# Weight units of a DMA-fed encoder layer loaded in two halves, on two queues

**Profiler page.** How to read it: one execution, slowest core, us unless ns; L and a number is a source line. 1 busy time by engine, 2 the same in 40 slices (tenths; PEclk the granted TensorE clock), 3 DMA queues, 4 the chain that set the end, 5 groups by cost and what they waited for, 6 DMA issues and landing times.

```text
span 777.1 us, 7906 instructions; the slowest of 8 cores (772.0 to 777.1 us)
## 1 busy us (share of the span) xinstructions
PE 610.1 (79%) x2850; PEld 311.2 (40%) x2850; DVE 353.7 (46%) x1029; ACT 159.0 (20%) x423; POOL 205.8 (26%) x138
## 2 busy tenths in 40 slices
PE   3999988888899999978866756434257799999775
PEld 1544533333356655423323545333245333543211
DVE  3011010021012110003366999999999986385321
ACT  0110110103112111001210899610392000000001
POOL 3000000000000000000051638949366874334310
PEclk9899999999999999999976657755558999999999
DMA  8999999999999999999999999999989999999995
GB/s 254 335 335 340 337 341 338 337 340 339 338 338 338 339 338 338 342 339 339 337 309 333 325 331 336 331 332 330 334 296 321 325 332 334 329 331 330 331 337 170
DMA packets 37195, 254.11 MB, mean 327 GB/s; under 512 B 5692, under 2 KB 5948, under 8 KB 6579
## 3 DMA queue, kind: packets, MB, share of 16 engines
q1 hardware_dynamic: 18436, 131.86, 50.3%
q0 software_dynamic: 18576, 121.48, 46.9%
q10 hardware_dynamic: 144, 0.26, 0.2%
HBM read 265.81 MB, written 0.52 MB: 343 GB/s over the span
## 4 chain that ended last, share of the span: by engine, by line
PE 35%; DMA 30%; DVE 20%; issue 11%; ACT 3%; POOL 1%; SPq 0%; POOLq 0%; ACTq 0%; DVEq 0%
DMA w_raw<-weights 15%; PE ps_g L1139 9%; DMA raw_slots<-peer_v,v_idx 9%; DVE raw_slots L1035 9%; PE ps_g L1125 8%; PE ps_g L1408 6%; DMA raw_slots<-peer_u,idx 3%; DVE z_slot L1035 3%; DMA hgd_slot<-peer_v,v_idx 3%; PE ps_t L1149 2%; PE ps_x L1199 2%; PE ps_s L1179 2%; DVE ps_x L843 1%; PE ps_t L1350 1%; ACT ob L573 1%
## 5 line engine op out<-in xcount | busy, mean ns | idle before, releaser
L1139 PE MATMUL ps_g<-w_raw,op 128*64 128x512 f32 x512 | 126.7, 621 | 26.4 <-DMA w_raw<-weights 25.2
L367 POOL DMA_INDIRECT z_slot<-peer_u,idx x18 | 34.6, 1921 | 393.8 <-DVE idx L757 373.8
L1035 DVE SCALAR_TENSOR_TENSOR raw_slots<-raw_slots,n 128x2048 f32<-128x2048 f32 x41 | 93.0, 2287 | 4.7 <-DMA raw_slots<-peer_u,idx 4.6
L1408 PE MATMUL ps_g<-raw_slots,foldc 128*64 128x512 f32 x320 | 74.9, 601 | 8.8 <-DMA raw_slots<-peer_v,v_idx 8.7
L367 POOL DMA_INDIRECT raw_slots<-peer_u,idx x41 | 73.9, 1802 | 25.6 <-DVE raw_slots L1035 14.9
L1125 PE MATMUL ps_g<-w_raw,xg 128*128 128x512 f32 x128 | 60.5, 634 | 12.7 <-DMA w_raw<-weights 12.7
L1139 PEld LDWEIGHTS ps_g<-w_raw,op 128*64 128x64 f32 x512 | 33.9, 139 | 87.4 <-issue 53.7
L379 POOL DMA_INDIRECT raw_slots<-peer_v,v_idx x39 | 49.0, 1258 | 42.2 <-PE ps_g L1408 30.5
L1149 PEld LDWEIGHTS ps_t<-cst,ysb 128*128 128x128 f32 x304 | 38.4, 198 | 33.2 <-issue 30.8
L634 DVE TENSOR_TENSOR h<-h,ps_t 128x256 f32<-128x256 f32 x8 | 3.4, 422 | 103.7 <-PE ps_t L1149 103.7
L1339 PE MATMUL ps_x<-use_tab,oat 128*128 128x128 f32 x128 | 25.9, 373 | 28.7 <-DVE ps_x L843 17.1
(11 more groups left out here) (272 smaller groups left out, 831.6 us busy)
## 6 DMA issues: line engine op xcount, KB each, us to landing
w_raw<-weights SPq DMA_DIRECT2D x120, 1024.0 KB, 34.3
memf<-mem_f SPq DMA_DIRECT2D x1, 2048.0 KB, 36.8
x_fm<-x_win SPq DMA_DIRECT2D x1, 1024.0 KB, 7.9
poolw<-pool_w SPq DMA_DIRECT2D x1, 1024.0 KB
keyf<-keys SPq DMA_DIRECT2D x1, 1024.0 KB, 30.8
raw_slots<-peer_u,idx POOLq DMA_INDIRECT x41
raw_slots<-peer_v,v_idx POOLq DMA_INDIRECT x39
z_slot<-peer_u,idx POOLq DMA_INDIRECT x18
```

Source lines behind the costliest of these rows:

```text
L367: pool.indirect_dma_start(slot[n % SLOTS], None, peer_u, bass.IndirectOffsetOnAxis(ap=idx[:, i, k:k + 1], axis=0)).then_inc(rows_in[n % SL ...
L1035: dve.scalar_tensor_tensor(rows, rows, 1.0, n3[:, :], ALU.mult, ALU.mult, accum_out=dots[:, i, k:k + 1]).then_inc(dot_ok, 1)
L1139: ins = pe.matmul(bank[half, :], a, w, start=j == 0 and n < 2, stop=last and n >= 2)
L1408: ins = pe.matmul(ps_g[b][s * TOK:(s + 1) * TOK, :], foldc[:, i, k], slot[m % SLOTS][:, c * COLS:(c + 1) * COLS], start=False, stop=n == T ...
```

**Starting point.**

| what | value |
|---|---|
| median of 3 runs | 772.27 us (771.07 to 772.82) |
| the profiled execution | 778.9 us, span of its slowest core 777.1 us |
| busy of the span: PE, DVE, ACT, POOL | 79%, 46%, 20%, 26% |
| SP's queue | 131.86 MB, 50.3% of 16 engines |
| GpSimd's queue | 121.48 MB, 46.9% of 16 engines |
| HBM read over the span | 265.81 MB, 343 GB/s |
| chain that ended last | PE 35%, DMA 30%, DVE 20%, issue 11% |

**Computes.**

```python
h = h + concat([spatial_gating(u, v), multiscale_pool(xp)]) @ w_out      # u, v, xp from rmsnorm(h) @ w_in
h = h + memory_cross_attention(h, mem, g_q, g_mem, w_q, w_kv, w_o)
n = rmsnorm(h, g_peer)
idx, gates = peer_retrieve(n, w_query, sub_keys)                        # (T, 8, 16) indices
ue = take(u_table, idx); ve = take(v_table, idx)
a = gelu(einsum('td,thkd->thk', n, ue)) * gates
h = h + einsum('thk,thkd->td', a, ve)
return rmsnorm(h, g_final)
```

**Change tried.** From unit 15 on SP loads partitions 0 to 63 of a unit and GpSimd, on its own queue, partitions 64 to 127. Both wait for the same `unit_done`, and the upper half has semaphores of its own, for which TensorE waits as well. The first 15 units are loaded by SP alone, in two transfers each. GpSimd issues its 105 transfers in program order ahead of all gathers.

```diff
         w_landed = [sem(f"w_landed{n}") for n in range(RAW)]
+        w_upper = [sem(f"w_upper{n}") for n in range(RAW)]
...
             def load_unit(u):
                 if u >= RAW:
                     sp.wait_ge(unit_done, u - RAW + 1)
-                sp.dma_start(w_raw[:, u % RAW].rearrange("p k n -> p (k n)"), wts[u]).then_inc(w_landed[u % RAW], 16)
+                sp.dma_start(w_raw[0:P // 2, u % RAW].rearrange("p k n -> p (k n)"), wts[u][0:P // 2]).then_inc(w_landed[u % RAW], 16)
+                if u < RAW:
+                    sp.dma_start(w_raw[P // 2:P, u % RAW].rearrange("p k n -> p (k n)"), wts[u][P // 2:P]).then_inc(w_landed[u % RAW], 16)
...
             pool.tensor_copy(h[:, :, :], x_fm[:, :, TOK:WIN]).then_inc(h_init, 1)
+            for u in range(RAW, N_UNITS):
+                pool.wait_ge(unit_done, u - RAW + 1)
+                pool.dma_start(w_raw[P // 2:P, u % RAW].rearrange("p k n -> p (k n)"), wts[u][P // 2:P]).then_inc(w_upper[u % RAW], 16)
             for n in range(2 * TILES):
                 gather(n)
...
-                pe.wait_ge(w_landed[s], 16 * (u // RAW + 1))
+                pe.wait_ge(w_landed[s], 16 * (u // RAW + 2))
+                if u >= RAW:
+                    pe.wait_ge(w_upper[s], 16 * (u // RAW))
```

**Forecast.** The prediction took the kernel to be bound by its transfers almost from end to end. It summed 772.3 + 1.7 (rate) + 1.5 (order of the halves) = 775.5 us, with a range of 768 to 784 us.

**Effect.** Run time went up by 16.4%.

The changed kernel takes 898.47 us (895.16 to 902.34, 4 runs) beside 771.67 us for the kernel before (770.97 to 772.82, 4 runs). The ratio is 1.1643, with a 95% interval of 1.1583 to 1.1703: 127 us slower, on every core (spans 880.8 to 899.1 us).

A forecast was written before the change was run, and what follows sets the result against it.

The forecast's parts named there:

- The rate: Weights on GpSimd's queue: 55 MB at 331 instead of 338 GB/s would cost 3.5 us; half counted, 1.7 us.
- The order of the halves: Weight loads: upper halves run ahead, first gathers come 10 to 16 us later, the hole at 565 us widens; 1.5 us.
- The other side: Weight loads: two queues close gaps, raising 338 GB/s about 1%, ending at 769 us; faster by over 0.2% had 0.22.

**Why the prediction was wrong.**

**The rate, the step that failed.** The prediction priced the new transfers by what the queue costs: at worst the gathers' 331 instead of 338 GB/s for 55 MB, 3.5 us, of which it counted 1.7 us. The rate went from 338 to 253 GB/s in 200 to 300 us, in the middle of the weights' part, and the last weight was used 118 us later, of the 122 us by which the two profiled executions differ (127 us between the medians). At 253 instead of 338 GB/s the 110 MB of the units from 15 on alone take about 109 us longer, an estimate from these two rates. That the kernel is bound by its transfers, the prediction's starting point, held, and so the lost rate came out as time. The prediction asked which queue carries a transfer and not which partitions it goes to. Before the change all the large loads and gathers went to all 128 partitions, so no row of that trace priced a transfer to 64 neighbouring ones.

**The main cause of the 127 us is the destination of each transfer, partitions 0 to 63 or 64 to 127.** With everything else kept (two queues, 512 KB, the same contiguous reads of HBM) and only the halves made of even and odd partitions, the rate was 339 GB/s and the kernel took 771.7 and 772.96 us beside 898 us. So neither the second queue nor the size of 512 KB makes the loss. With the halves kept and SP's queue alone, it took 942.86 us at 226 GB/s. And where only lower halves were in flight, the changed kernel moved 205 GB/s. By the Trainium skill, page "SBUF — State Buffer", section "Door 1: The DMA port swizzle (why `[64,N]` ≈ `[32,N]`)", SBUF has 16 ports for DMA, partitions 0 to 63 lie on the eight even ones and 64 to 127 on the eight odd ones, and eight ports end near 218 GB/s (196 GB/s measured there at 1 MiB). By that rule, the trace agrees: 205 GB/s with lower halves alone, and 339 GB/s once each transfer takes every second partition and so reaches both groups. That it is these ports is the page's account; the runs show the effect of the partitions and don't see a port.

**Both halves in flight don't add up to a full transfer.** Through most of the weights' part a lower half is under way on SP's queue (58.2 us from issue to landing, median) and upper halves come and go on GpSimd's (15.5 us). Together they reached 253 GB/s in the window of 200 to 300 us on the slowest core, and 292 on the fastest. Why not more was not tested. That two queues do somewhat better than one queue on which lower and upper halves alternate (898 beside 943 us) was measured; its mechanism wasn't.

**The order of the halves, the second term, 1.5 us.** The prediction said that upper halves run ahead, that the query units and with them the first gather come 10 to 16 us later, and that VectorE's late start widens the hole in the gathers near 565 us. The kernel with even and odd partitions has this order at the full rate, and the kernel with whole units in turn on the two queues has the same rate without it; so their traces can be compared. The halves do land apart, 36.0 us after the issue on SP's queue and 18.4 us on GpSimd's (medians), but the delay isn't there. The first gather (start and length in us), with even and odd partitions and then with whole units:

```profile
385.96 1.01 POOL L370 DMA_INDIRECT z_slot<-peer_u,idx  x1 [25.26 <-PE ps_g L1147]
```

```profile
391.07 1.01 POOL L371 DMA_INDIRECT z_slot<-peer_u,idx  x1 [25.25 <-PE ps_g L1148]
```

Even and odd partitions, v_idx (first and last start) and then the window of 565 to 575 us (at its end: granted clock, DMA share, GB/s):

```profile
L902 DVE SCALAR_TENSOR_TENSOR v_idx<-dropped,expert x2: 183/188/192, 548.1 to 630.7; 128x32 uint32<-128x32 f32 x2
```

```profile
565.00:575.00 10.00, 5.35 (x23) 4.46 (x22) 10.00 (x11) 9.62 (x34) 8.78 (x5) 0.50 0.98 310
```

The first gather comes 5 us earlier than with whole units, the last matmul on a weight starts at 408.0 beside 410.8 us, and v_idx is written 1.4 us later (548.1 beside 546.7 us). In 565 to 575 us the DMA share is 0.98 at 310 GB/s, where the kernel before had 0.81 at 274: the hole is not wider. The trace of the kernel before (first gather at 389.86 us, last weight at 421.3 us) is a poorer measure here, as its profiled execution took 778.9 us, 7 us more than its median. The order of the halves and the 120 further transfers together cost some 2 us (771.7 and 772.96 beside 770.1 and 770.54 us). So the 1.5 us may be of the right size, but the path that was to lead there, the late first gather, was not seen; what the 2 us are was not tested.

**The other side.** The prediction's best case was that two queues close gaps and raise 338 by 1%, for 769 us. Whole units on two queues ran at 338 GB/s and took 770.1 and 770.54 us beside 768.4 to 770.49 us for the kernel before in the same series: there was nothing to gain.

**What to carry to other kernels.**

When a load is split, split it so that each transfer still spans all partitions (whole tiles in turn, or every second partition), and price the shape of a transfer before the queue that carries it. A queue or DMA share near 1 only says that packets are under way: read the GB/s beside it, since 205 and 339 GB/s both showed a share of 1. A second queue brought nothing to a stretch that one queue already kept full (338 GB/s with one and with two).

**What the hardware showed that was not expected.**

- Transfers to 64 neighbouring partitions: 205 GB/s with lower halves alone in flight, 226 GB/s with lower and upper halves in turn on one queue, 253 GB/s with both on two queues; to every second partition, 339 GB/s. All are of the slowest core.
- The DMA share shows nothing of this slowing: 1.02 at 205 to 253 GB/s.
- Rows of 4 KB to all partitions, at every second 4 KB of HBM, ran at 299 GB/s (DMA share 0.93) where rows of 8 KB ran at 338. The cause is open.
